# Two weight sums of each pair on VectorE, and a new order of work at the turn from up to down units

### What is the reference?

```
x = x + jnp.square(jax.nn.relu(hm @ w_up[i])) @ w_down[i]          # MLP, 4 groups of 1024 inner features
u = jnp.take(expert_down, eid); act = gelu(einsum('thkd,td->thk', u, xb))
out = einsum('thk,thkd->td', gate * act, take(expert_up, eid))     # experts, done densely with gates of zero
```

### Which lines change?

Sums S1 and S2 are formed on VectorE (`sum_1`, `sum_2`, counted in a new list `FIRST_SUMS`); GpSimd keeps S3 and S4, S3 first. `sum_1` of A stands between `scale` and `gate` of the last up unit. In that unit `lo_step` goes ahead of `inner_lo_step`. After it the orders on VectorE and ScalarE are new for all three pairs, and `LOWS` and `HIGHS` with them. The three token sums share one counted semaphore instead of three. P5 of A waits for the token splits chunk by chunk instead of for all at its start.

```
+FIRST_SUMS = [(p, s) for p in range(PAIRS) for s in (1, 2)]
+SUMS = [(p, s) for p in range(PAIRS) for s in (3, 4)]

 def p5(i, p):                                    # TensorE
+    def tokens_there(q):
+        pe.wait_ge(t_lo_ready.sem, i * Q + (t_lo_ready.base + q + 1))
     after(pe, fast_lo, LOWS, i, p, "S1")
-    if p == A_:
-        pe.wait_ge(t_lo_ready.sem, i * Q + (t_lo_ready.base + Q))
-    product(beside(p, 1), unit_part(slots_of(p)[1], 0), token_sum(T1), start=True)...
+    product(..., before=tokens_there if p == A_ else None)...

+def sum_1(i, p):                                 # VectorE
+    loaded(dve, i, units_of(p)[1])
+    a21, a22 = (raw_halves(slots_of(p)[1])[:, :, e, :] for e in range(2))
+    nc.vector.tensor_tensor(s_raw[:, 0, :, :], a21, a22, ALU.add).then_inc(s_first.sem, 1)
+
+def sum_2(i, p):
+    after(dve, s_first, FIRST_SUMS, i, p, 1)
+    a11 = raw_halves(slots_of(p)[0])[:, :, 0, :]
+    nc.vector.tensor_tensor(s_raw[:, 1, :, :], s_raw[:, 0, :, :], a11, ALU.subtract).then_inc(s_first.sem, 1)

 VectorE, fast_body, last up unit and turn:
  before: scale 7, gate 7, inner_lo 7, lo_step 9, tokens_lo 2, a1_lo A, token_sums 3, add_plain 0, s1_lo A, a22_lo A,
          tokens_lo 3, s2_lo A, add_plain 1, add_p1 A, s4_lo A, add_p5 A, s3_lo A, a1_lo B, s1_lo B, a22_lo B, add_u2 A,
          s2_lo B, add_upper A, s4_lo B, add_p1 B, add_u3 A, s3_lo B, a1_lo C, add_p5 B, add_u2 B, s2_lo C, add_lower A,
          s1_lo C, a22_lo C, add_upper B, s4_lo C, add_p1 C, add_u3 B, s3_lo C, add_p5 C, lo_step, add_u2 C,
          add_lower B, lo_step, add_u3 C, add_upper C, add_lower C
  after:  scale 7, sum_1 A, gate 7, lo_step 9, inner_lo 7, token_sums 3, a1_lo A, sum_2 A, tokens_lo 2, add_plain 0,
          s1_lo A, tokens_lo 3, s2_lo A, add_plain 1, add_p1 A, s4_lo A, add_p5 A, a22_lo A, s3_lo A, add_u2 A, a1_lo B,
          sum_1 B, sum_2 B, add_upper A, s1_lo B, s2_lo B, add_p1 B, add_u3 A, a22_lo B, add_p5 B, a1_lo C, add_u2 B,
          s4_lo B, add_lower A, sum_1 C, sum_2 C, s3_lo B, add_upper B, s1_lo C, add_p1 C, s2_lo C, add_u3 B, a22_lo C,
          add_p5 C, s4_lo C, add_u2 C, s3_lo C, add_lower B, lo_step, lo_step, add_u3 C, add_upper C, add_lower C
 ScalarE, after hi_step 10:
  before: tokens_hi 3, then for A and for B (hi_step 12 ahead of it) s1, a22, sums 2, 4, 3; hi_step 14, C: sum 2, s1, a22, sums 4, 3
  after:  s1 A, tokens_hi 3, sums 2, 4 A, a22 A, sum 3 A, hi_step 12, s1 B, sum 2 B, a22 B, hi_step 14, sums 4, 3 B,
          s1 C, sum 2 C, a22 C, sums 4, 3 C

 def weight_sums(i, p):                           # GpSimd
     loaded(pool, i, k0)
     loaded(pool, i, k1)
     if p:
-        after(pool, fast_lo, LOWS, i, p - 1, "S1")
-    nc.gpsimd.tensor_tensor(s1, a21, a22, ALU.add).then_inc(s_summed.sem, 1)
-    if p:
-        after(pool, fast_lo, LOWS, i, p - 1, "S2")
-    after(pool, s_summed, SUMS, i, p, 1)
-    nc.gpsimd.tensor_tensor(s2, s1, a11, ALU.subtract).then_inc(s_summed.sem, 1)
-    if p:
         unit_ready(pool, w.lo_ready, i, units_of(p - 1)[1])
     nc.gpsimd.tensor_tensor(s_raw[:, 2, :, :], a11, a21, ALU.subtract).then_inc(s_summed.sem, 1)
-    after(pool, s_summed, SUMS, i, p, 2)
+    after(pool, s_first, FIRST_SUMS, i, p, 2)
     nc.gpsimd.tensor_tensor(s_raw[:, 3, :, :], a12, s_raw[:, 1, :, :], ALU.subtract).then_inc(s_summed.sem, 1)
```

More of the change, by code:

```diff
@@ L1711, in plain, with product @@
                         mm.then_inc(w.unit_done.sem, 1)
-                    def product(out, weight, part, start=False, stop=False):
+                    def product(out, weight, part, start=False, stop=False, before=None):
                         for q in range(Q):
+                            if before:
+                                before(q)
                             for n, (a, b) in enumerate(((0, 0), (0, 1), (1, 0))):
@@ L1843, in sum_hi @@
                     def sum_hi(i, p, s, product):
-                        after(act, s_summed, SUMS, i, p, s)
+                        if s == 2:
+                            after(act, s_first, FIRST_SUMS, i, p, 2)
+                        else:
+                            after(act, s_summed, SUMS, i, p, s)
                         if p:
@@ L2014, in fast_body @@
                                 tokens_lo(i, k // 2 - 1)
+                            elif k == C - 1:
+                                sum_1(i, A_)
                             gate(i, k)
-                            if k < C - 1:
-                                w.lo_step(dve, i, k + w.AHEAD, per)
+                            w.lo_step(dve, i, k + w.AHEAD, per)
                             inner_lo_step(i, k)
-                        w.lo_step(dve, i, C - 1 + w.AHEAD, per)
+                        token_sums(i, Q - 1)
+                        a1_lo(i, A_)
+                        sum_2(i, A_)
                         tokens_lo(i, Q - 2)
-                        a1_lo(i, A_)
-                        token_sums(i, Q - 1)
                         add_plain(i, 0)
                         s1_lo(i, A_)
-                        a22_lo(i, A_)
                         tokens_lo(i, Q - 1)
@@ L2031, in fast_body @@
                         add_p5(i, A_)
+                        a22_lo(i, A_)
                         s3_lo(i, A_)
+                        add_u2(i, A_)
                         a1_lo(i, B_)
+                        sum_1(i, B_)
+                        sum_2(i, B_)
+                        add_upper(i, A_)
                         s1_lo(i, B_)
-                        a22_lo(i, B_)
-                        add_u2(i, A_)
                         s2_lo(i, B_)
-                        add_upper(i, A_)
-                        s4_lo(i, B_)
                         add_p1(i, B_)
                         add_u3(i, A_)
+                        a22_lo(i, B_)
+                        add_p5(i, B_)
+                        a1_lo(i, C_)
+                        add_u2(i, B_)
+                        s4_lo(i, B_)
+                        add_lower(i, A_)
+                        sum_1(i, C_)
+                        sum_2(i, C_)
                         s3_lo(i, B_)
-                        a1_lo(i, C_)
-                        add_p5(i, B_)
-                        add_u2(i, B_)
+                        add_upper(i, B_)
+                        s1_lo(i, C_)
+                        add_p1(i, C_)
                         s2_lo(i, C_)
-                        add_lower(i, A_)
-                        s1_lo(i, C_)
+                        add_u3(i, B_)
                         a22_lo(i, C_)
-                        add_upper(i, B_)
+                        add_p5(i, C_)
                         s4_lo(i, C_)
-                        add_p1(i, C_)
-                        add_u3(i, B_)
+                        add_u2(i, C_)
                         s3_lo(i, C_)
-                        add_p5(i, C_)
+                        add_lower(i, B_)
                         w.lo_step(dve, i, per, per)
-                        add_u2(i, C_)
-                        add_lower(i, B_)
                         w.lo_step(dve, i, per + 1, per)
```

56 lines of the change are left out of this document (29 added, 27 removed).

### What does the profiler show before the change?

One profiled execution on the slowest core, in us unless ns is written; L12 is line 12 of the kernel. 1 busy time (PEld: TensorE's weight loads), 2 busy tenths in 40 slices (PEclk: granted clock), 3 DMA queues, 4 the chain that ended last, 5 costly groups with the idle time before them and its releaser, 6 DMA issues. The chain is left out here.

```text
span 3027.9 us, 46324 instructions
## 1 busy us (share of the span) xinstructions
PE 2945.7 (97%) x16938; PEld 2407.4 (80%) x16938; DVE 2005.1 (66%) x3431; ACT 1155.0 (38%) x1697; POOL 645.4 (21%) x437
## 2 busy tenths in 40 slices
PE   9999999999999999999999999999999999999998
PEld 7656888889978888788877888876896888778886
DVE  4665389999836655577787777666455464576764
ACT  3355123244443433333343333424125352444332
POOL 0200055565432131012221112020220000021220
PEclk9999999999999999999999999999999999999999
DMA  4212234455575455233332433332102233223332
GB/s 140 92 50 72 83 116 128 140 195 222 229 250 200 152 202 180 78 124 119 123 117 84 125 120 122 109 91 63 30 3 83 91 118 115 66 73 95 97 97 70
DMA packets 107076, 353.21 MB, mean 117 GB/s; under 512 B 11681, under 2 KB 12705, under 8 KB 105410
## 3 DMA queue, kind: packets, MB, share of 16 engines
q1 hardware_dynamic: 106946, 351.42, 35.7%
HBM read 298.95 MB, written 52.43 MB: 116 GB/s over the span
## 5 line engine op out<-in xcount | busy, mean ns | idle before, releaser
L154 ACT ACTIVATE weights_hi<-weights_raw 128x1024 fp32r<-128x1024 f32 x429 | 448.6, 1052 | 509.8 <-PE psum L196 243.9
L196 PE MATMUL psum<-act_hi,weights_hi 128*128 128x512 f32 x1592 | 632.1, 397 | 4.9 <-PEq L1329 1.7
L196 PE MATMUL psum<-act_lo,weights_hi 128*128 128x512 f32 x1592 | 628.8, 395 | 0.0
L196 PE MATMUL psum<-act_hi,weights_lo 128*128 128x512 f32 x1592 | 628.8, 395 | 0.0
L162 DVE TENSOR_TENSOR weights_lo<-weights_raw,weights_hi 128x1024 fp32r<-128x1024 f32 x339 | 438.4, 1296 | 113.4 <-ACT weights_hi L154 113.0
L196 PEld LDWEIGHTS psum<-act_hi,weights_hi 128*128 128x128 f32 x1592 | 298.5, 187 | 81.1 <-issue 8.8
L196 PEld LDWEIGHTS psum<-act_hi,weights_lo 128*128 128x128 f32 x1592 | 298.4, 187 | 73.0
L196 PEld LDWEIGHTS psum<-act_lo,weights_hi 128*128 128x128 f32 x1592 | 298.4, 187 | 72.8 <-issue 1.2
L182 PE MATMUL psum<-inner_hi,weights_hi 128*128 128x512 f32 x688 | 274.0, 398 | 10.0 <-DVE weights_lo L162 10.0
L2113 POOL TENSOR_TENSOR weight_sums<-weights_raw 128x512 f32<-128x512 f32 x30 | 45.4, 1514 | 1093.6 <-DMA weights_raw<-in_u_mlp 545.3
L182 PE MATMUL psum<-inner_hi,weights_lo 128*128 128x512 f32 x688 | 271.8, 395 | 0.0
(11 more groups left out here) (498 smaller groups left out, 5999.1 us busy)
## 6 DMA issues: line engine op xcount, KB each, us to landing
weights_raw<-in_u_experts SPq DMA_DIRECT2D x256, 512.0 KB, 3.6
gates_dram<-gates_stage SPq DMA_DIRECT2D x8, 4096.0 KB, 12.2
gates_of_group<-gates_dram SPq DMA_DIRECT2D x16, 2048.0 KB, 12.1
weights_raw<-in_u_mlp SPq DMA_DIRECT2D x64, 512.0 KB, 3.6
ups_dram<-up_products SPq DMA_DIRECT2D x64, 256.0 KB, 2.2
up_group<-ups_dram SPq DMA_DIRECT2D x8, 2048.0 KB, 8.9
weights_raw<-in_u_in SPq DMA_DIRECT2D x24, 512.0 KB, 4.5
weights_raw<-in_u_merge SPq DMA_DIRECT2D x24, 512.0 KB, 3.6
```

The costliest lines, as they stand in the source:

```text
L154: self.nc.scalar.activation(self.hi[slot][:, :, :], self.raw[:, slot, :].rearrange("p (c n) -> p c n", c=C), ACT.Copy).then_inc(self.hi_re ...
L196: mm = self.nc.tensor.matmul(out, w[slot][:, c, :], a[:, j, 0:tokens], start=first and n == 1, stop=last and n == 3 * len(chunks))
```

### How fast was the old version?

| what | us |
|---|---|
| median of 3 runs | 3023.58 (3023.39 to 3025.37) |
| the profiled execution | 3029.73 |
| its span in the profile | 3027.9 |
| TensorE busy in the span | 2945.7 |

### Faster or slower?

The edit saved 1.5% of the run time.

The changed kernel takes 2977.32 us (median of 4, 2976.88 to 2978.50) against 3024.47 for the kernel before, measured together: ratio 0.9845, 95% interval 0.9828 to 0.9862. The forecast was 2978, in a range of 2971 to 2996.

What follows compares the result with a forecast made beforehand. TensorE was taken as the bound, losing 52.7 us in ten fast groups to late VectorE work; less 7.5 remaining, 45.2 saved takes the span from 3027.9 to 2982.7, less 4.3 gives 2978, range 2971 to 2996.

Steps and rivals of the forecast that it cites:

- the lock: VectorE instructions with two SBUF inputs grow by 1.1 us when they meet a GpSimd sum, making VectorE late.
- The hole between scale and gate: Last up unit: VectorE sat 0.70 us waiting for ScalarE, so sum 1 of A there costs the path nothing.
- The held splits: VectorE splits lengthened by GpSimd's sums 3 and 4, such as a1_lo (B), ending 87.30, and s1_lo (B), ending 90.47.
- P1 and P5 of B the only late products: Turn of B: new TensorE waits, with restart, of 0.2 us at P1 and 0.35 at P5 a group.
- The four-part wait: P5 of A, one wait a chunk: priced at nothing, far bound 0.1 us each, 3 us in all.
- waits met just in time: Two TensorE waits a group, each still costing a restart of 0.1 us: 0.2 a group.
- a sum of four waits: Each group's waits at first down unit, unit 9's lo_step, P5 and P7 of A: 2.0, 0.4, 1.95, 1.25 us, all gone.
- the walk: Second expert group's turns of A, B and C timed instruction by instruction; remaining loss put at 0.75 us a group.
- Waits come back at B: Rival, B and C: two more splits a group held just before TensorE needs them, 27 us back, 3005; chance 0.11.
- Balance alone: Rival: only VectorE's load counts, 4.8 us a group gained, 6 x 0.60 paid, 12 in all, 3012; chance 0.05.
- The lock only moves: Rival: VectorE's new sums and waits on GpSimd's remaining six eat the 5.3 us a group, 3023.6; chance 0.05.
- Slow VectorE sums: Rival, ahead of s1_lo of B and C: sums at 2.3 us each give 6.4 a group, 3035; chance 0.05.

Runs made afterwards that it cites:

- e9: The kernel of e2 with P5 of A waiting for its token splits chunk by chunk: 3031.93 us.
- e10: The kernel of e5 with add_u2 of A put ahead of sum_1, sum_2 and the splits of B: 3007.30 us.
- e2: Sums 1 and 2 on VectorE, but in the order of the kernel before and with P5's one wait: 3036.12 us, ratio 1.0051.
- e5: Sums 1 and 2 on VectorE, new order for pair A only, order of before from there on, P5 with one wait: 3007.09 us.
- e1: The changed kernel's new order, but all four sums on GpSimd again: 2994.88 us, ratio 0.9921.
- e6: The changed kernel with sums 3 and 4 on VectorE too, GpSimd idle: 2971.98 us, ratio to before 0.9833.
- e11: All four sums on VectorE, but in the order of the kernel before and with P5's one wait: 3034.24 us.
- e4: The kernel before with each GpSimd sum formed over 32 of its 128 columns (output not the reference's): 2977.06 us.
- e3: The changed kernel with P5 of A waiting once for all token splits: 2979.96 us, one execution.

### Why was the prediction right?

**What bounds it, and the lock.** Right. The holes in TensorE's row held the time, and the change filled them: the groups gave 47.8 of the 52.7 put down as lost, where 45.2 were forecast. The Trainium skill, SBUF — State Buffer, Who interferes with whom, says that a VectorE instruction with two SBUF inputs contends with a GpSimd one that reads SBUF, and calls the port pair that they share an exclusive lock. This case's traces agree: a1_lo grew from 1.22 to 2.20 over a sum of 1.29 and ended 1.08 behind the sum, and the addition with one input in PSUM kept 0.68.

**Part by part.** `lo_step` of the first down unit at 1.22: 1.21. Sums at 0.60 from start to start, 0.72 where one waits for the other: so they are (the 0.71 used was right). The hole between scale and gate took sum 1: gate starts 0.78 behind the sum. The held splits, from start to the next start: s1_lo of A put at 1.10, measured 1.11; a1_lo of B 2.15, measured 2.12; s1_lo of B 1.26, measured 1.33. P1 and P5 of B the only late products: yes, 0.2 and 0.4 for the 0.2 and 0.35 forecast. At C no product came late, unit 15 had landed, and VectorE did not stop at sum_1. The four-part wait cost nothing.

**Sizes that were off.** The pace of a group without waits is 85.74 and not 85.9, so before lost some 54 and not 52.7. The 0.2 a group for waits met just in time did not show: 0.66 remains, where I had 0.75. The trace of before shows 40 waits and not 44, so each cost 0.3 beside the idle time by the prediction's own sum. That the forecast came within 1 us is partly luck: the medians give 47.2 saved where 45.2 were forecast, and before, timed together with the change, stood 0.9 higher than the 3023.6 that the sum started from.

**The reason that was too simple.** The prediction took the loss for a sum of four waits, each with its own cause, and took each away. That gave the right total because the walk also showed VectorE ahead at every product behind them. The runs with parts of the change refute it as a rule: e9 and e10 took single waits away and gained 0.6 (the clock) and 0.05 a group, and e2 missed by 32 us on the same reasoning. What a group loses is how late VectorE is at the last product it is late for: P7 of A before (P6 of B in one group), P5 of B now, P2 of B in e2, e5, e9 and e10. The walk along VectorE's list had that in it; the sum did not. The prediction also does not name VectorE's own pause of 1.04 ahead of s1_lo of A, which the new order closed.

**The rivals.** Waits come back at B: only the 0.6 that the forecast held. Balance alone: refuted, as e2 and the change have the same instructions at periods of 92.2 (mean) and 86.4; but ahead of the last late product it is only the amount that counts (e5, e10). The lock only moves: refuted with the order held fixed, as the period is 87.79 with four sums on GpSimd (e1), 86.40 with two and 85.74 with none (e6); yet e2 and e11 show the way in which no gain comes true, a move with no change of order, slower than before by 0.5% in both (e11 by one execution). Slow VectorE sums: 0.69 each. That moving work between GpSimd and VectorE might not help is what the Trainium skill, Perfetto Trace Analysis, Optimizing Scalar/DVE Operations, says; in this case it helped in the new order and not in the old.

**What stays open.** Why two waits of 2.38 us are followed by different clocks in e2; how much of e4 came from the sums being done sooner, since duration and readiness were cut together; and how the gain of the new order parts between VectorE's list and ScalarE's. The counted semaphore of the token sums was not tried alone; e4 reaches 86.33 without it.

### What carries over to other kernels?

Where two engines lock each other out, ask what a moved instruction costs on either side: here a GpSimd sum cost VectorE some 0.8 us by holding it (the prediction's 97 us for 120 sums), and only 0.60, or 0.72 with a wait between, when VectorE made it itself. Treat an engine that works off a written list as one chain: count the work, the holds and the engine's own pauses ahead of the last product that waits for it, not the waits along the way, and expect that removing an earlier wait only moves it. A move and its order belong together: by the traces the order alone gave 3.4 us a group, the move alone lost 0.9, and both together gave 4.8.

### What did the runs show of the hardware?

TensorE's granted clock can fall to its lower level in the middle of dense work. In the fast groups of e2 and e11 TensorE had twenty waits of 2.4 to 2.7 us; behind ten of them (four and six) it was at 0.50 or 0.51, behind the other ten at 1.00. In e2 the fall cost 1.0 us a group (92.63 against 91.65). No wait of up to 1.76 us in a fast group was followed by it in any run.

The length of one wait does not decide it alone. Early in the kernel before, in code that the change does not touch, two waits of 1.02 and 0.83 us with three matmuls between them were followed by it:

```profile
253.69 0.47 PE L196 MATMUL psum<-act_hi_a,weights_hi 128*128 128x512 f32 x1 [1.02 <-DVE act_lo_a L1171]
...
255.46 0.80 PE L196 MATMUL psum<-act_hi_a,weights_hi 128*128 128x512 f32 x1 [0.83 <-DVE act_lo_a L1171]
```

and the busy times from there (columns as in e2):

```profile
255.46:258.86 3.40, 3.40 (x8) 2.72 (x9) 1.96 (x3) 0.77 (x2) 0.00 (x0) 0.50 0.00 0
```

The same two waits stand in all fourteen runs. The clock fell behind them in before, e2, e3 and e6 and stayed up in the other ten; what decides is not shown.

A matmul that had to wait puts off the next one too: it starts 0.34 us later instead of 0.23 for 512 columns (1370.89 to 1371.23 in the kernel before), and 0.23 instead of 0.12 for 256 columns (1380.70 to 1380.93 in the changed one), also where the trace shows no idle time.
